# The order of three ScalarE steps per head and of five gate products in a gated-delta-rule stage

## The chip, the cores and the metric

The kernel runs on one core of a Trainium2 chip. The metric is the device time of one execution in microseconds (us). The profile is of one such execution, taken by the hardware profiler; its times are us from the start of the span unless ns stands beside them. Engines: PE is TensorE's matmul, PEld its weight load, DVE VectorE, ACT ScalarE, POOL GpSimd, SP SyncE, which issues nearly all DMAs.

## What is computed

The program is two transformer blocks on 512 tokens of width 1024: a gated delta-rule mixer with an MLP, then a mixer of sparse and latent attention. The change lies in the first mixer alone. Cut to what matters there:

```
proj = h @ w_in                        # q, k, v, z of 8 heads x 128, gates b and a
q, k, v = silu(causal_conv(proj_qkv))  # 4 taps
q, k = l2_normalize(q), l2_normalize(k)
lower = strict_tril(k_beta @ k.T) * decay          # per chunk
sol = solve(lower + I, [v * beta, k_beta * exp(gc)])
for each chunk: v_new = u - w @ state
                o = q_dec @ state + attn @ v_new
                state = state * gl + k_dec.T @ v_new
o = o * rsqrt(mean(o * o) + eps) * norm_w * silu(z)
y = o.reshape(S, 1024) @ w_out
```

## The kernel before

Each engine has its own instruction stream, written out by hand in a fixed order; engines meet at semaphores only. An engine that waits holds up everything behind it in its stream, and nothing is reordered.

Every projection is cut into units of 128 output columns (`k0`, `q0`, `v0`, `z0` and so on, in the order of `DN_ORDER`: the gates, all k, q0, v0, all z, then q1, v1, q2, ...). A unit is 24 matmuls of 128x128 by 512 (L2251), because weights and inputs are split into a high and a low half and three of the four products are kept. The high half of a weight is written by ACT (`split_hi`, L743), the low half by POOL (`split_lo`, L1240, a subtraction of two SBUF tensors), both into a ring of four slots. Two PSUM banks take the units in turn, so a unit starts only when the unit two before it has been read (`consumed`): a z unit when its gate product stands (`z_silu`, L1536).

**The inversion.** The diagonal 32x32 blocks of the lower triangles are inverted by DVE in 31 steps (`j` from 0 to 30), each a product (L1549) and a subtraction (L1552). PE runs the z units meanwhile; ACT takes the tanh of each (`z_tanh`, L849). After certain steps DVE forms a gate product `z_silu(h)`; five stand in the loop, three behind it. `level_32a` (L2436) then begins to put the blocks together.

**The delta stage** has one turn of a loop for each head h, four chunks each, and prepares head g = h + 1 on the way (`ahead`). The projections of later heads fill PE between the small steps: 48 matmuls to a head, q and v of a head further on; the output projection of the finished heads takes the fillers' place from the turn h = 6 on. The names of the steps near the end of a turn:

- PE: `qk_products(g)` (L2483), `q_sums(g)` (L2491, sums of the squares of q), fillers, `v_rows(g)` (L2498, turns v), six fillers, then `v_new(g, 0)` of the next turn (L2512, reads `vbeta`), four fillers, `level_32a` (L2436).
- ACT: `q_squares(g)` (L797), `next_split` (L743, the high half of a weight two heads on), `conv_tanh(v g)` (L784, tanh of the values), `out_hi(h - 1)` (L903, the high half `ahi` of the output of the head before, from `gf`), `o_squares` of chunks 2 and 3 (L899, row sums into `osum`), `parts`.
- DVE: `silu2(v g)` (L1472, `vT` from `th` and `acc`), `out_rows`, `attention(g)`, `out_base(h)` (L1644, `obase` from `osum` and `qeps`, 128x4), `q_norm(g)` (L1599), `v_side(g)` (L1611, writes `vbeta`), `base_turned` (L1572), `decay_min`.
- POOL: the low half of q's weights, `out_low(h - 1)` (L1290, `alo`), the low half of v's weights (`next_split`, L1240), `out_power(h)` (L1294).

The tiles `osum`, `qeps`, `obase`, `th`, `acc`, `stage`, `whi` and `wlo` lie in SBUF; the products `ps` in PSUM. Of the waits that matter here, `out_base` is the one that isn't plain from the names:

```
dve.wait_ge(s["o_sq"], h * 4 + 4)      # out_base: all four o_squares of head h
pe.wait_ge(s["vb_ready"], h + 1)       # v_new: v_side of its head
```

Of the kernel before, what the change touches and what calls it, by code (L numbers as in the profile page):

```python
# [154 lines left out]
def build(nc, A, out, const_cols, const2_cols):  # L155
# [3 lines left out]
    with ctx:  # L159
# [12 lines left out]


        nconst = max(b for _, b in const_cols.values())
        place[0] += -(place[0] + 4 * const_cols["upto"][0]) % 128
        const_at = place[0]
# [80 lines left out]
        assert place[0] <= scratch  # L257
        place[0] = scratch
        const2 = sb("const2", [P, max(b for _, b in const2_cols.values())])
        place[0] += -place[0] % 128  # L260
        K2 = {n: const2[:, a:b] for n, (a, b) in const2_cols.items()}
# [270 lines left out]
        def bank_of_unit(name):  # L532
            return UNIT[name] % 2
# [203 lines left out]
        def _(act):  # L737
            def split_hi(n, slot, cols=P, ks=KT):

                act.wait_ge(w_in[slot], (n - slot) * (16 // RING) + 16)  # L740
                if not isinstance(n, int) or n >= RING:
                    act.wait_ge(s["w_used"], n - RING + 1)
                act.activation(whi[:, slot, 0:ks, 0:cols], stage[:, slot, 0:ks, 0:cols], ACT.Copy).then_inc(s["w_hi"], 1)  # L743
# [26 lines left out]
            def tap0(name):  # L770

                i, h, n = CONV[name], int(name[1]), UNIT[name]
                act.wait_ge(s["w_used"], n + 1)
                if i >= 2:
                    act.wait_ge(s["seq_ready"], i - 1)
                act.activation(acc[:, i % 2], ps[:, bank_of_unit(name), :], ACT.Copy,  # L776
                               scale=convw[:, 9 + "qkv".index(name[0]), h:h + 1]).then_inc(s["conv0"], 1)

            def conv_tanh(name):
                i = CONV[name]  # L780
                act.wait_ge(s["conv1"], i * 3 + 3)
                if i:
                    act.wait_ge(s["seq_ready"], i)
                act.activation(th[:, :], acc[:, i % 2], ACT.Tanh, scale=0.5).then_inc(s["tanh"], 1)  # L784
# [9 lines left out]
            def q_squares(h):  # L794
                act.wait_ge(s["seq_ready"], CONV[f"q{h}"] + 1)
                act.wait_ge(s["qss_ps"], h) if h else act.wait_ge(s["k_sq"], CH * H)
                act.activation(sq[:, :], qT[:, h % 2], ACT.Square).then_inc(s["q_sq"], 1)  # L797

            def next_split(name):
                n = UNIT[name] + RING  # L800
                split_hi(n, n % RING)
# [56 lines left out]
            def decay_t(g):  # L858
                act.wait_ge(s["dmin"], (g + 1) * CH)
                act.activation(dec[:, g % 2], dec[:, g % 2], ACT.Exp).then_inc(s["dexp"], 1)  # L860

            def turned_32(g):
                act.wait_ge(s["l32_ps"], g + 1)
                act.activation(turned32[0:M32, :, :].rearrange("p c (b o l) -> p (c b) o l", o=2, l=32)[:, :, 1, :],
                               ps[0:M32, 4, 0:CH * 64].rearrange("p (b l) -> p b l", l=32), ACT.Copy).then_inc(s["l32_ev"], 1)

            def inv_32(g):
                act.wait_ge(s["l32_r"], g + 1)
                act.wait_ge(s["parts_ready"], g + 1)
                r = ps[:, 6, CH * 64:].rearrange("p (c b l) -> p c b l", b=2, l=32)  # L870
                for b in range(2):
                    rows_ = slice((2 * b + 1) * BLK, (2 * b + 2) * BLK)
                    act.activation(inv[rows_, :, 2 * b * BLK:(2 * b + 1) * BLK], r[2 * b * BLK:(2 * b + 1) * BLK, :, b, :], ACT.Copy, scale=-1.0)\
                        .then_inc(s["l32_inv"], 1)

            def turned_64(g):
                act.wait_ge(s["l64_ps"], g + 1)
                act.activation(turned64[0:64, :, 64:], ps[0:64, 4, 0:CH * 64].rearrange("p (c l) -> p c l", l=64), ACT.Copy)\
                    .then_inc(s["l64_ev"], 1)

            def v_new(h, c):
                act.wait_ge(s["v_ps"], h * 4 + c + 1)
                act.activation(vnew[:, c, :], ps[:, 3, 0:P], ACT.Copy, scale=-1.0 if c else 1.0).then_inc(s["v_ev"], 1)

            def o_first(h, c):
                act.wait_ge(s["o1_ps"], h * 3 + c)
                if c > 1:
                    act.wait_ge(s["o_ready"], h * 4 + c)
                elif h:
                    act.wait_ge(s["o_ready"], h * 4)  # L890
                act.activation(o1[:, :], ps[:, 3, P:2 * P], ACT.Copy, scale=gates[:, h, 1, c:c + 1]).then_inc(s["o1_ev"], 1)

            def o_squares(h, c):
                act.wait_ge(s["o_ready"], h * 4 + c + 1)
                if h * 4 + c:
                    act.wait_ge(s["o_sq"], h * 4 + c)
                if c == 0 and h:
                    act.wait_ge(s["o_base"], h)
                act.activation(ojunk[:, :], onat[:, c, :], ACT.Square, accum_out=osum[:, c:c + 1]).then_inc(s["o_sq"], 1)  # L899

            def out_hi(h):
                act.wait_ge(s["g_f"], h + 1)
                act.activation(ahi[0][:, h], gf[:, :], ACT.Copy).then_inc(s["g_hi"], 1)  # L903
# [27 lines left out]
            for h in range(H):  # L931
                g = h + 1
                ahead = g < H
                v_new(h, 0)
                if ahead:
                    turned_32(g)
                    decay_t(g)
                    tap0(f"q{g}")
                v_new(h, 1)
                if ahead:  # L940
                    inv_32(g)
                o_first(h, 1)
                if ahead:
                    next_split(f"q{g}")
                else:
                    out_hi(h - 1)
                o_squares(h, 0)
                v_new(h, 2)
                if ahead:
                    conv_tanh(f"q{g}")  # L950
                o_first(h, 2)
                if ahead:
                    turned_64(g)
                o_squares(h, 1)
                if ahead:
                    tap0(f"v{g}")
                v_new(h, 3)
                o_first(h, 3)
                if ahead:
                    q_squares(g)  # L960
                    next_split(f"v{g}")
                    conv_tanh(f"v{g}")
                    if h:
                        out_hi(h - 1)
                o_squares(h, 2)
                o_squares(h, 3)
                if g + 1 < H:
                    parts(g + 1)
# [452 lines left out]
        def _(dve):  # L1421
# [112 lines left out]
            def z_silu(h):  # L1534
                dve.wait_ge(s["ztanh"], h + 1)
                dve.scalar_tensor_tensor(out=zs[:, h], in0=th[:, :], scalar=1.0, in1=ps[:, bank_of_unit(f"z{h}"), :],  # L1536
                                         op0=ALU.add, op1=ALU.mult).then_inc(s["z_ready"], 1)
# [2 lines left out]
            dve.wait_ge(s["lb_ps"], 2)  # L1540
            dve.wait_ge(s["zeroed"], 9)
            for j in range(BLK - 1):
                if j in (2, 10, 16, 21, 27):
                    z_silu((2, 10, 16, 21, 27).index(j))
                n, m = BLK - 1 - j, j + 1
                product = ps[:, 5, 0:n * m].rearrange("p (r c) -> p r c", c=m)
                if j:
                    dve.wait_ge(s["inv_step"], 2 * j)
                dve.tensor_tensor(product, lower_blocks[:, j + 1:, j:j + 1].broadcast_to([P, n, m]),  # L1549
                                  blocks[:, j:j + 1, 0:m].broadcast_to([P, n, m]), ALU.mult).then_inc(s["inv_step"], 1)  # L1550
                dve.wait_ge(s["inv_step"], 2 * j + 1)
                dve.tensor_tensor(blocks[:, j + 1:, 0:m], blocks[:, j + 1:, 0:m], product, ALU.subtract)\  # L1552
                    .then_inc(s["inv_step"], 1)
# [123 lines left out]
            for h in range(H):  # L1677
                g = h + 1
# [1455 lines left out]
```

## Time and profile before

| | |
|---|---|
| three runs | 1090.21, 1089.91, 1093.22 us (median 1090.21) |
| the profiled execution | 1093.28 us |
| its span, first to last instruction | 1091.5 us |
| busy share | PE 98%, PEld 81%, DVE 56%, ACT 43%, POOL 44% |
| mean granted TensorE clock | 0.993 |

The span is 1.8 us shorter than the profiled execution's own time. A busy share is a mean over the whole program; matmuls overlap in PE's pipeline, so a PE that is busy throughout may still be short of its peak. A clock of 1.00 is 2.4 GHz, 0.50 is 1.2 GHz.

### The profile page before, as it was taken

What the parts mean: (1) busy time and instruction counts of PE and PEld (TensorE: products, weight loads), DVE (VectorE), ACT (ScalarE), POOL (GpSimd) and SP (SyncE); (2) the same over time, 40 slices, a digit from 0 to 9 for tenths busy, and PEclk for the clock granted to TensorE, in tenths of its full rate; (3) what the DMA queues carried; (4) which work ended last, traced back from release to release, by engine and by line L of the source; (5) the groups of instructions that cost most, each with busy time, mean ns of one, the idle gap of its engine ahead of it and who ended that gap; (6) DMA issues with size and microseconds to landing.
All of it is one profiled execution on the core that took longest, in us unless ns stands there. A gap on an engine that the chain in (4) does not pass through costs nothing. (4 is left out here: it accounts for less than half of the span.)

```text
span 1091.5 us, 16275 instructions
## 1 busy us (share of the span) xinstructions
PE 1065.9 (98%) x5659; PEld 879.3 (81%) x5659; DVE 607.3 (56%) x1365; ACT 472.8 (43%) x1057; POOL 483.1 (44%) x276
## 2 busy tenths in 40 slices
PE   7999999999999999999999999999999999989996
PEld 6888888888878888888888888877788888757775
DVE  6777757767647555512122125446956765554667
ACT  6654345566543431531331333343334434454545
POOL 5786322332436775774575575356222122113230
PEclk9999999999999999999999999999999999999999
DMA  7554431211106254344442543514113012000011
GB/s 222 141 131 131 108 96 49 78 55 53 54 17 200 69 174 142 110 159 144 121 154 84 166 149 103 150 30 106 40 39 68 21 39 59 19 11 15 20 64 77
DMA packets 167157, 100.08 MB, mean 92 GB/s; under 512 B 30424, under 2 KB 160812, under 8 KB 166060
## 3 DMA queue, kind: packets, MB, share of 16 engines
q1 hardware_dynamic: 166924, 99.06, 31.3%
q8 instruction: 43, 0.70, 0.3%
q14 instruction: 30, 0.25, 0.1%
q10 hardware_dynamic: 160, 0.07, 0.0%
HBM read 95.69 MB, written 3.16 MB: 91 GB/s over the span
## 5 line engine op out<-in xcount | busy, mean ns | idle before, releaser
L1240 POOL TENSOR_TENSOR wlo<-stage,whi 128x1024 fp32r<-128x1024 f32 (+1 forms) x105 | 273.7, 2611 | 216.7 <-ACT whi L743 216.5
L2251 PE MATMUL ps<-hhi,whi 128*128 128x512 f32 (+1 forms) x728 | 311.1, 427 | 3.0 <-DVE gated L2013 1.9
L2251 PE MATMUL ps<-hhi,wlo 128*128 128x512 f32 (+1 forms) x728 | 294.9, 405 | 0.0
L2251 PE MATMUL ps<-hlo,whi 128*128 128x512 f32 (+1 forms) x728 | 286.1, 397 | 0.0
L2251 PEld LDWEIGHTS ps<-hhi,whi 128*128 128x128 f32 (+1 forms) x728 | 137.3, 189 | 39.0 <-issue 6.5
L743 ACT ACTIVATE whi<-stage 128x1024 fp32r<-128x1024 f32 x104 | 109.7, 1056 | 120.6 <-PE ps L2251 88.3
L2251 PEld LDWEIGHTS ps<-hhi,wlo 128*128 128x128 f32 (+1 forms) x728 | 137.6, 189 | 30.3 <-issue 6.3
L1338 POOL TENSOR_TENSOR wlo<-stage,whi 128x1024 fp32r<-128x1024 f32 (+3 forms) x40 | 73.4, 1835 | 190.9 <-ACT whi L1030 190.9
L2251 PEld LDWEIGHTS ps<-hlo,whi 128*128 128x128 f32 (+1 forms) x728 | 137.4, 189 | 23.6
L2251 PE MATMUL ps<-ahi,whi 128*128 128x512 f32 x312 | 124.6, 400 | 3.4 <-POOL alo L1290 3.4
L1118 ACT ACTIVATE prob<-ps,aneg 128x128 f32<-128x128 f32 (+1 forms) x96 | 50.6, 528 | 172.6 <-DVE aneg L2044 119.5
L2251 PE MATMUL ps<-ahi,wlo 128*128 128x512 f32 x312 | 122.7, 393 | 0.0
L2251 PE MATMUL ps<-alo,whi 128*128 128x512 f32 x312 | 122.6, 393 | 0.0
L1770 DVE TENSOR_TENSOR hf<-relu 128x512 f32<-128x512 f32 x32 | 27.7, 865 | 112.2 <-ACT relu L1006 108.5
L1776 DVE TENSOR_TENSOR xT<-xT,ps 128x512 f32<-128x512 f32 x32 | 22.0, 688 | 102.7 <-PE ps L2251 102.7
L2251 PEld LDWEIGHTS ps<-ahi,whi 128*128 128x128 f32 x312 | 59.0, 189 | 15.2 <-POOL alo L1290 3.9
L2251 PEld LDWEIGHTS ps<-alo,whi 128*128 128x128 f32 x312 | 58.9, 189 | 11.9
L2251 PEld LDWEIGHTS ps<-ahi,wlo 128*128 128x128 f32 x312 | 59.0, 189 | 10.8
L1465 DVE SCALAR_TENSOR_TENSOR acc<-ps,convw,acc 128x511 f32<-128x511 f32 (+2 forms) x72 | 53.6, 745 | 10.1 <-ACT acc L776 8.6
L1006 ACT ACTIVATE relu<-ps 128x512 f32<-128x512 f32 x32 | 19.1, 598 | 92.6 <-PE ps L2251 92.6
L3038 PEld LDWEIGHTS ps<-v,probT 128*128 128x128 f32 x320 | 45.3, 191 | 5.5 <-issue 0.3
L1320 POOL TENSOR_TENSOR alo<-hf,ahi 128x512 fp32r<-128x512 f32 x32 | 45.3, 1415 | 8.5 <-ACT ahi L1000 8.5
(399 smaller groups left out, 1758.3 us busy)
## 6 DMA issues: line engine op xcount, KB each, us to landing
stage<-dn_w_in SPq DMA_DIRECT2D x32, 512.0 KB, 4.3
stage<-mlp_w_up SPq DMA_DIRECT2D x32, 512.0 KB, 4.6
stage<-mlp_w_down SPq DMA_DIRECT2D x32, 512.0 KB, 4.5
mod_w<-ada_w SPq DMA_DIRECT2D x8, 1536.0 KB, 6.6
stage<-w_in SPq DMA_DIRECT2D x17, 512.0 KB, 3.6
gcrow<-gc_rows SPq DMA_DIRECT2D x16, 256.0 KB, 3.7
stage<-dn_w_out SPq DMA_DIRECT2D x8, 512.0 KB, 3.4
stage<-w_in SPq DMA_DIRECT2D x9, 256.0 KB, 3.1
```

The costliest lines, as they stand in the source:

```text
L743: act.activation(whi[:, slot, 0:ks, 0:cols], stage[:, slot, 0:ks, 0:cols], ACT.Copy).then_inc(s["w_hi"], 1)
L1006: act.activation(relu[:, m % 2], up_bank(q, m), ACT.Relu).then_inc(s["mlp_relu"], 1)
L1118: act.activation(prob[:, i % 2, 0:keys], ps[:, 2 + i % 2, 0:keys], ACT.Exp, scale=SCALE if kind == "nsa" else SCALE_M, bias=aneg[:, i % 2: ...
L1240: pool.tensor_tensor(wlo[:, slot, 0:ks, 0:cols], stage[:, slot, 0:ks, 0:cols], whi[:, slot, 0:ks, 0:cols], ALU.subtract).then_inc(s["w_lo" ...
L1320: pool.tensor_tensor(alo[0][:, m], af[:, m % 2], ahi[0][:, m], ALU.subtract).then_inc(s["mlp_lo"], 1)
L1338: pool.tensor_tensor(wlo[:, n % RING, 0:ks, 0:cols], stage[:, n % RING, 0:ks, 0:cols], whi[:, n % RING, 0:ks, 0:cols], ALU.subtract).then_ ...
L1465: dve.scalar_tensor_tensor(out=a[:, t:T], in0=u[:, 0:T - t], scalar=convw[:, (3 - t) * 3 + seq, h:h + 1], in1=a[:, t:T], op0=ALU.mult, op1 ...
L1770: dve.tensor_tensor(af[:, m % 2], relu[:, m % 2], relu[:, m % 2], ALU.mult).then_inc(s["mlp_f"], 1)
L1776: dve.tensor_tensor(xT[:, m], xT[:, m], ps[:, (U_MLP + m) % 2, :], ALU.add).then_inc(s["res"], 1)
L2251: mm = pe.matmul(bank, w[:, slot, k - ks[0], 0:width], x[:, k], start=(i == 0), stop=(i == len(todo) - 1))
L3038: mm = pe.matmul(ps[:, value_bank(i), 0:DK], probT[:, i % 2, c * P:(c + 1) * P], v, start=(c == 0), stop=(c == qt))
```

## The change

Two orders are written anew; no instruction is added, removed or altered. In the inversion loop the second to the fifth gate product move from the steps 10, 16, 21 and 27 to 5, 11, 16 and 22. In the turn of a head, `out_hi` moves ahead of `q_squares`, and `conv_tanh` ahead of `next_split`.

```
@@ scalar engine, delta stage, turn of head h
                 o_first(h, 3)
                 if ahead:
-                    q_squares(g)
-                    next_split(f"v{g}")
-                    conv_tanh(f"v{g}")
                     if h:
                         out_hi(h - 1)
+                    q_squares(g)
+                    conv_tanh(f"v{g}")
+                    next_split(f"v{g}")
                 o_squares(h, 2)
                 o_squares(h, 3)
@@ vector engine, inversion of the blocks
             for j in range(BLK - 1):
-                if j in (2, 10, 16, 21, 27):
-                    z_silu((2, 10, 16, 21, 27).index(j))
+                if j in (2, 5, 11, 16, 22):
+                    z_silu((2, 5, 11, 16, 22).index(j))
```

How it moves instructions. DVE, inversion steps 4 and 5 (`zs` is the gate product, L1536):

```order
 L1549 TENSOR_TENSOR ps<-ps,blocks 128x135
 L1552 TENSOR_TENSOR blocks<-blocks,ps 128x27x5
+L1536 SCALAR_TENSOR_TENSOR zs<-th,ps 128x512
 L1549 TENSOR_TENSOR ps<-ps,blocks 128x156
 L1552 TENSOR_TENSOR blocks<-blocks,ps 128x26x6
```

The second gate product stands five steps earlier in DVE's stream. The third, ahead of step 11 where the second stood ahead of step 10:

```order
 L1549 TENSOR_TENSOR ps<-ps,blocks 128x220
 L1552 TENSOR_TENSOR blocks<-blocks,ps 128x22x10
-L1536 SCALAR_TENSOR_TENSOR zs<-th,ps 128x512
 L1549 TENSOR_TENSOR ps<-ps,blocks 128x231
 L1552 TENSOR_TENSOR blocks<-blocks,ps 128x21x11
+L1536 SCALAR_TENSOR_TENSOR zs<-th,ps 128x512
 L1549 TENSOR_TENSOR ps<-ps,blocks 128x240
```

So each later gate product stands five steps ahead of its place before; the eight keep their order. ACT, end of a turn of the delta stage for h from 1 to 6 (`ahi` is the high half of the output, `sq` the squares of q, `whi` the weight's high half, `th` the tanh, `ojunk,osum` the squares of the output):

```order
 L883 ACTIVATE vnew<-ps 128x128
 L891 ACTIVATE o_72<-ps,gates 128x128
+L903 ACTIVATE ahi_63<-gf 128x512
 L797 ACTIVATE sq<-qT 128x512
-L743 ACTIVATE whi<-stage 128x1024
-L784 ACTIVATE th<-acc 128x512
-L903 ACTIVATE ahi_63<-gf 128x512
+L784 ACTIVATE th<-acc 128x512
+L743 ACTIVATE whi<-stage 128x1024
 L899 ACTIVATE ojunk,osum<-onat 128x128 x2
```

The weight's high half is now the last of the four, right ahead of the squares of the output; in the turn h = 0, which has no `out_hi`, only it and the tanh change places. The streams of PE, POOL and SP are the same as before.

## Rows read from the trace of the kernel before

**Rows 1.** The page: busy time of PE, share of the span, instructions.
```profile
PE 1065.9 (98%) x5659; PEld 879.3 (81%) x5659; DVE 607.3 (56%) x1365; ACT 472.8 (43%) x1057; POOL 483.1 (44%) x276
```

**Rows 2.** Windows: length, busy PE, PEld, DVE, ACT, POOL, PE clock, DMA share, GB/s.
```profile
161.60:169.97 8.37, 7.32 (x36) 6.08 (x36) 6.41 (x15) 4.99 (x15) 3.38 (x2) 0.80 0.24 63
316.43:321.00 4.57, 2.66 (x14) 1.90 (x13) 0.75 (x1) 2.11 (x3) 1.26 (x1) 1.00 0.00 0
```

**Rows 3.** Timeline, inversion: start us, duration us, instruction, count [idle before it, releaser].
```profile
99.67 0.39 PE L2251 MATMUL ps<-hhi,whi 128*128 128x512 f32 x1
...
100.93 0.30 DVE L1552 TENSOR_TENSOR blocks<-blocks,ps 128x135 f32<-128x135 f32 x1
...
105.80 0.50 PE L2251 MATMUL ps<-hhi,whi 128*128 128x512 f32 x1 [0.53 <-DVE zs L1536]
...
128.19 0.39 PE L2251 MATMUL ps<-hhi,whi 128*128 128x512 f32 x1
...
130.40 1.25 DVE L1572 STREAM_TRANSPOSE invT<-low 32x128 f32<-32x128 f32 x4 [0.70 <-DMA low<-inv_blocks]
...
133.63 0.81 PE L2436 MATMUL ps<-invT,lev 128*96 128x64 f32 x8
```

**Rows 4.** Timeline, end of the turn h = 0.
```profile
161.49 1.04 ACT L743 ACTIVATE whi<-stage 128x1024 fp32r<-128x1024 f32 x1
161.65 1.06 PE L2483 MATMUL ps<-qT,kT 128*128 128x128 f32 x8
...
162.61 2.36 POOL L1240 TENSOR_TENSOR wlo<-stage,whi 128x1024 fp32r<-128x1024 f32 x1 [6.70 <-ACT whi L743]
...
163.09 2.44 DVE L1472 SCALAR_TENSOR_TENSOR vT<-th,acc 128x512 f32<-128x512 f32 x1 [1.46 <-ACT th L784]
...
165.58 0.98 PE L2498 MATMUL ps<-const,vT 128*128 128x128 f32 x4 [1.05 <-DVE vT L1472]
...
168.49 0.63 PE L2512 MATMUL ps<-vbeta,invT 128*128 128x128 f32 x2
```

**Rows 5.** Timeline, end of the turn h = 1, which h = 2 to 5 repeat.
```profile
185.65 1.06 PE L2483 MATMUL ps<-qT,kT 128*128 128x128 f32 x8
...
186.55 0.95 PE L2491 MATMUL ps<-const,sq 128*128 128x1 f32 x8
...
187.48 0.30 ACT L899 ACTIVATE ojunk<-onat 128x128 f32<-128x128 f32 x1
...
188.50 0.47 DVE L1644 SCALAR_TENSOR_TENSOR obase<-osum,qeps 128x4 f32<-128x4 f32 x1
...
189.18 0.69 DVE L1611 TENSOR_TENSOR vbeta<-ps,vgain 128x512 f32<-128x512 f32 x1
...
189.92 0.30 PEld L2512 LDWEIGHTS ps<-vbeta,invT 128*128 128x128 f32 x2 [0.22 <-DVE vbeta L1611]
...
189.97 0.44 PE L2512 MATMUL ps<-vbeta,invT 128*128 128x128 f32 x2
```

**Rows 6.** Single lines (ns least/median/most), and timeline 322 to 336 us.
```profile
L1472 DVE SCALAR_TENSOR_TENSOR vT<-th,acc x8: 692/693/2437, 93.0 to 293.4; 128x512 f32<-128x512 f32 x8
...
L1644 DVE SCALAR_TENSOR_TENSOR obase<-osum,qeps x8: 147/469/471, 166.2 to 313.5; 128x4 f32<-128x4 f32 x8
...
L903 ACT ACTIVATE ahi<-gf x8: 616/619/629, 187.0 to 318.1; 128x512 fp32r<-128x512 f32 x8
...
322.30 16.02 POOL L1240 TENSOR_TENSOR wlo<-stage,whi 128x1024 fp32r<-128x1024 f32 x6 [2.25 <-ACT whi L743]
...
333.63 2.36 DVE L1733 SCALAR_TENSOR_TENSOR cact<-cact,vec 128x8 f32<-128x8 f32 x1
```

**Rows 7.** Timeline, end of the turn h = 6.
```profile
292.00 1.06 PE L2483 MATMUL ps<-qT,kT 128*128 128x128 f32 x8
...
295.32 0.68 PE L2251 MATMUL ps<-ahi,whi 128*128 128x512 f32 x1 [1.48 <-POOL alo L1290]
...
299.55 0.38 PE L2512 MATMUL ps<-vbeta,invT 128*128 128x128 f32 x2
```

## The prediction, made before the changed kernel was run

> **What bounds the kernel now.** I read the page first: PE is busy 98% of the span [rows 1]. With so little idle time a change of order can give back only what PE loses while it waits, or while its clock is low, and it costs whatever new wait it gives PE. So I looked along PE's timeline, in the stretch from the z units to the end of the delta stage, for starts that come later than the usual spacing. Three places answer to the change.
>
> In the inversion, 24 matmuls of an unhindered unit take 133.63 − 128.19 = 5.44 us. The five units z2 to z6 take 128.19 − 99.67 = 28.52, where 5 × 5.44 = 27.20 would do: 1.32 lost, and the row at 105.80 says to whom: DVE's gate product [rows 3].
>
> At the end of the turn h = 0, `v_rows` waits 1.05 for `vT` [rows 4], and the mean granted clock over that stretch is 0.80, so part of it ran at 1.2 GHz [rows 2]. From `qk_products` to the next `v_new` it takes 168.49 − 161.65 = 6.84 [rows 4]; in the turn h = 1, with neither, 189.97 − 185.65 = 4.32 [rows 5]. Lost: 2.52, of which 1.05 is the wait and 1.47 what follows it.
>
> At the end of h = 6 a filler of the output projection waits 1.48 for `alo`. The same stretch takes 299.55 − 292.00 = 7.55 [rows 7]: 3.23 lost, 1.75 of it behind the wait; the matmul that ends the wait lasts 0.68 against 0.50 for the one that ended the wait at 105.80 [rows 3, 7], so the clock was low here too.
>
> The turns h = 1 to 5 have no such loss. But the load of `vbeta` for `v_new` starts right behind its DVE step (189.18 + 0.69 = 189.87, load at 189.92) after waiting 0.22 for it, and the matmul follows at 189.97 [rows 5]. DVE has no slack there: what delays `v_side` delays PE by as much.
>
> **The change, part by part.** *The gate products.* Step 4's subtraction is done by 101.23 [rows 3], so the second product can be ready some 4 us ahead of the start at 105.80 that waits for it now. DVE does the same work in total, so its end is not moved, only PE's five units close up: −1.32. The first place to lose it again is `level_32a(0)`, which needs the transposes that a DMA releases; they end at 130.40 + 1.25 = 131.65 and don't move, while PE would come at 133.63 − 1.32 = 132.31. That is 0.66 to spare, so I take −1.32 whole; the bounds are −1.32 and 0, if a later wait takes all of it.
>
> *The tanh ahead of the weight's high half, h = 0.* The tanh starts at 161.49 instead of behind the 1.04 of the split, so the product for `vT` may start about 162.1, when POOL has nothing to run, and needs 0.69 instead of 2.44 [rows 4, 6]. Both the late tanh and the long `vT` go: −2.52, low clock included.
>
> *The high half of the output first, h = 6.* It moves ahead of three ACT steps, two of about 0.62 and one of 1.04 [rows 4, 6], so `alo` is ready some 2.2 us earlier, more than the 1.48 waited: −3.23. In h = 1 to 5 nobody waits for it: 0. The squares of q come one step of 0.62 later. Counted back from the squares of the output at 187.48 they end no later than 187.48 − 1.04 − 0.62 + 0.2 = 186.0 (0.1 of overlap per step); the sums that read them start at 186.55 [rows 5]. So 0; were that cover gone, it would cost up to 0.62 a head.
>
> *What the weight's high half now stands in front of.* It is the last of the four, ending about 187.48 + 0.10 (steps overlap by 0.10, as the split's does). POOL begins the low half 0.08 behind it (162.61 against 161.49 + 1.04) [rows 4], so at 187.66, and runs 2.36, to 190.02. Before, POOL had `out_low` there, and `out_base` came in as it ended. `out_base` needs the squares of the output, which ACT makes behind the split; it can't be ahead of POOL any more. Is that a wait? The trace has three rows for it. `vT`, made of two SBUF tensors, took 2.44 instead of 0.69 under the very same POOL instruction, and ended at 165.53, so it got going at 164.84, 0.13 before POOL's row ends at 164.97 [rows 4, 6]. A product of only 128x8, two SBUF tensors again, took 2.36 amid a row of POOL's splits [rows 6]. And `out_base` itself has a median of 469 ns against a least of 147 [rows 6]. So a small instruction waits as a large one does.
>
> With that, `out_base` of h = 1 starts at 190.02 − 0.13 = 189.89 and ends at 190.04, against 188.50 + 0.47 = 188.97 now: 1.07 later. `q_norm` and `v_side` stand right behind it (`v_side` 0.21 behind its end), and `v_new` waits for `v_side` without slack [rows 5]. Behind `v_new` stands all the rest of PE; behind `v_side` on DVE stand `base_turned` and `decay_min`, which shift by the same 1.07 as PE does and make no second loss. PE meets the same order in each turn: 5 × 1.07 = +5.35 for h = 1 to 5, and +1.07 for h = 6. For h = 0: tanh at 161.49, split about 162.01 to 163.05, POOL 163.13 to 165.49, `out_base` done 165.51, `v_side` 165.72 to 166.41, `v_new` at 166.51; unhindered it would be 161.65 + 4.32 = 165.97, so +0.54. Bounds of a head's wait: 0 if POOL's instruction doesn't hold `out_base` up, 1.07 as reckoned; I take 1.07, by the row of the 128x8 product, the nearest in kind.
>
> The Trainium skill (SBUF — State Buffer, section Who interferes with whom) states that a DVE instruction with two SBUF inputs and a GpSimd instruction that reads SBUF exclude each other: whichever starts first holds the port for its whole length. It speaks against this change as the rows do. By its letter DVE would start only at POOL's end, 0.13 later than the rows show: 1.20 a head, and 7 × 0.13 = 0.9 more in the sum. The trace agrees but for that tail.
>
> *The sum.* −1.32 − 2.52 + 0.54 − 3.23 + 1.07 + 5.35 = −0.11 us: gains of 7.07 against new waits of 6.96. The profiled execution took 1093.28 in all (span 1091.5 and 1.8 around it), which would become 1093.2.
>
> *To the median.* The profiled execution lies 3.07 above the median run. The two stretches behind the waits, 1.47 and 1.75, make 3.22; if the clock doesn't fall in both in every execution, the median has less to win there. With both falls the median would be 1090.21 − 0.11 = 1090.1, with neither 1090.1 + 3.22 = 1093.3. No row says which; I take the middle, 1090.1 + 1.6 = **1091.7**.
>
> **The rivals.** *No new wait (10%).* `out_base` slips past POOL, or `v_side` has time after all. For it: under h = 1 to 5 now it does slip in between two POOL instructions. Against: there it comes as one of them ends. Then the whole 7.07 is won: 1083.1, or 1086.4 if the median has neither fall.
>
> *The clock falls in the new waits (15%), the other side.* Place: `v_new` at the head of each turn; price: about 1.6 a fall, the mean of 1.47 and 1.75. For it: waits of 1.05 and 1.48 were followed by a low clock. Against: those stood right behind `q_sums`, one-column matmuls; around 316 to 321, where fillers stand ahead of a wait, PE has only 2.66 busy in 4.57 and keeps 1.00 [rows 2], and the new wait has six fillers ahead of it. From the second fall on it decides: 1.5 above the median plus 3.2 passes 3.3. With three falls 1091.7 + 4.8 = 1096.5.
>
> *The gate products give nothing (10%).* Something between `level_32a(0)` and the first `v_new` takes the 1.3 back: 1093.0.
>
> **How the numbers follow.** My forecast, gains eaten by a new wait in every turn, has 65%: 1090.1 to 1093.3 by itself. A change under 0.3%, 3.3 us, can hardly be told from none with this kernel. The range of 1084.5 to 1096.0 leaves out about half of the first rival and half of the second, with a little of the rest. Faster by over 0.3%: all of the first rival and some 4% of other cases, 0.14. Slower: the second rival but for one fall alone, and the upper edge of my own case and of the third, 0.25. The same: 0.61.
>
> **What would show it.** Right: no wait for `zs` at 105.80 and `level_32a(0)` about 1.3 earlier; `vT` at 0.69 in h = 0; no wait for `alo` near 294; `obase` at about 1.5 us in seven heads (190.04 less the 188.50 of its start now), and PE idle about 1.1 ahead of `v_new` in six heads and 0.5 in one, released by `vbeta`. Wrong: `obase` long but PE without that wait; or a clock of 0.50 behind it.

## The result, and the profile after

| | before | after |
|---|---|---|
| median of 22 runs each | 1092.03 us | 1094.53 us |
| least and most | 1089.91, 1095.26 | 1091.39, 1097.79 |
| ratio of the runs | | 1.0018, 95% interval 1.0009 to 1.0026 |
| the profiled execution | 1093.28 | 1092.96 |

The change makes the kernel slower by 0.18%, 2.0 us of 1092 (1.0 to 2.8): less than the 0.3% that was taken as the bound for "the same", yet by its interval no zero. (The two medians lie 2.50 apart, which is inside the interval.) In the profiled execution three terms were won and five turns of the delta stage lost, nearly in balance.

The waits of PE from 92 to 345 us in the kernel after (us in total, times, longest):

```profile
PE ps L2512 <- DVE vbeta L1611: 5.9, 8, 0.9
PE ps L2251 <- POOL alo L1290: 1.9, 1, 1.9
```

The waits for `zs` and `vT`, and the one for `alo` in h = 6, are gone [rows 3, 4, 7]. One for `vbeta` has come in every turn from h = 0 to 6 (the eighth, under 0.2, stands ahead of the loop and was there before); the `alo` wait that is left is the one behind the last head, which neither kernel's order touches. The inversion, by the timeline of the kernel after:

```profile
100.50 0.39 PE L2251 MATMUL ps<-hhi,whi 128*128 128x512 f32 x1
...
101.63 0.68 DVE L1536 SCALAR_TENSOR_TENSOR zs<-th,ps 128x512 f32<-128x512 f32 x1
...
129.61 1.25 DVE L1572 STREAM_TRANSPOSE invT<-low 32x128 f32<-32x128 f32 x4 [0.39 <-DMA low<-inv_blocks]
...
133.14 0.81 PE L2436 MATMUL ps<-invT,lev 128*96 128x64 f32 x8
```

z2 starts 0.83 later than before in this execution, because the front of the program took longer; from there to `level_32a(0)` it is 133.14 − 100.50 = 32.64, where it was 133.63 − 99.67 = 33.96 [rows 3]. 1.32 won. The transposes end at 130.86, well ahead.

The end of the turn h = 0, and then of h = 1, after:

```profile
161.16 1.06 PE L2483 MATMUL ps<-qT,kT 128*128 128x128 f32 x8
161.52 1.04 ACT L743 ACTIVATE whi<-stage 128x1024 fp32r<-128x1024 f32 x1
161.65 0.69 DVE L1472 SCALAR_TENSOR_TENSOR vT<-th,acc 128x512 f32<-128x512 f32 x1 [0.51 <-ACT th L784]
...
162.64 2.39 POOL L1240 TENSOR_TENSOR wlo<-stage,whi 128x1024 fp32r<-128x1024 f32 x1 [7.24 <-ACT whi L743]
...
163.38 1.67 DVE L1644 SCALAR_TENSOR_TENSOR obase<-osum,qeps 128x4 f32<-128x4 f32 x1 [0.24 <-ACT ojunk L899]
...
166.01 0.49 PE L2512 MATMUL ps<-vbeta,invT 128*128 128x128 f32 x2 [0.37 <-DVE vbeta L1611]
```

```profile
182.92 1.06 PE L2483 MATMUL ps<-qT,kT 128*128 128x128 f32 x8
...
183.80 1.04 ACT L743 ACTIVATE whi<-stage 128x1024 fp32r<-128x1024 f32 x1
...
184.92 2.39 POOL L1240 TENSOR_TENSOR wlo<-stage,whi 128x1024 fp32r<-128x1024 f32 x1 [0.71 <-ACT whi L743]
...
185.67 1.66 DVE L1644 SCALAR_TENSOR_TENSOR obase<-osum,qeps 128x4 f32<-128x4 f32 x1
...
187.54 0.69 DVE L1611 TENSOR_TENSOR vbeta<-ps,vgain 128x512 f32<-128x512 f32 x1
...
188.29 0.49 PE L2512 MATMUL ps<-vbeta,invT 128*128 128x128 f32 x2 [0.89 <-DVE vbeta L1611]
```

Read the second fence from top to bottom: ACT's high half, POOL's low half behind it, and under it a product of 128x4 that takes 1.66 instead of 0.47 [rows 5] and ends with POOL's row (187.33 against 187.31). `vbeta` and PE follow. From `qk_products` to `v_new` it is 188.29 − 182.92 = 5.37 here (5.36 or 5.37 in each of the turns 1 to 6) against 4.32 [rows 5], 1.05 lost, and 166.01 − 161.16 = 4.85 in h = 0 against 6.84 [rows 4], 1.99 won. In h = 6:

```profile
294.35 1.06 PE L2483 MATMUL ps<-qT,kT 128*128 128x128 f32 x8
294.36 1.27 POOL L1290 TENSOR_TENSOR alo<-gf,ahi 128x512 fp32r<-128x512 f32 x1 [5.75 <-ACT ahi L903]
...
299.72 0.49 PE L2512 MATMUL ps<-vbeta,invT 128*128 128x128 f32 x2 [0.89 <-DVE vbeta L1611]
```

5.37 against 7.55 [rows 7]: 2.18 won. The sum of the profiled executions over these places is −1.32 − 1.99 − 2.18 + 5 × 1.05 = −0.24, and their times differ by −0.32. That these agree so well is partly luck: elsewhere the clock differs, as windows of the kernel after show (columns as in [rows 2], the seventh the granted clock):

```profile
160.00:170.00 10.00, 9.63 (x67) 8.23 (x66) 8.49 (x19) 7.48 (x20) 3.41 (x2) 1.00 0.25 67
...
311.00:326.00 15.00, 13.09 (x55) 10.25 (x54) 4.99 (x10) 7.45 (x14) 5.57 (x4) 0.89 0.00 0
...
970.00:990.00 20.00, 16.31 (x87) 11.12 (x86) 10.11 (x34) 10.43 (x28) 5.25 (x5) 1.00 0.01 1
```

The clock no longer falls near 165 nor near 295, but it falls near 321, where before it didn't; and it stays up near 981, where before it fell:

```profile
970.00:990.00 20.00, 16.32 (x82) 11.70 (x80) 9.34 (x32) 8.87 (x24) 4.98 (x4) 0.91 0.01 1
```

That last row is the kernel before.

### The profile page after: what moved, and what is told of

Its sections match the earlier page's. It is cut to its first block and busy times, and to the rows that moved or that the text cites. A ratio compares the mean times of both kernels' runs of the same rounds, so it can differ in the third digit from the quotient of the medians.

```text
span 1091.2 us, 16275 instructions
## 1 busy us (share of the span) xinstructions
PE 1062.7 (97%) x5659; PEld 877.3 (80%) x5659; DVE 615.6 (56%) x1365; ACT 472.9 (43%) x1057; POOL 482.5 (44%) x276
```

## The experiments

My theory: POOL's low half of the weights, which ACT's new order starts ahead of the squares of the output, keeps DVE's `out_base` from the second SBUF tensor that it reads, and PE waits for what stands behind. The rivals: the waits come from ACT's order whatever POOL does, the two ACT moves add up independently, or the gate products' gain is taken back. Ratios are to the kernel before, run on the same chip beside each.

**The gate products alone.** The diff to the kernel before:

```
-                if j in (2, 10, 16, 21, 27):
-                    z_silu((2, 10, 16, 21, 27).index(j))
+                if j in (2, 5, 11, 16, 22):
+                    z_silu((2, 5, 11, 16, 22).index(j))
```

> Only the gate products in their new places, ScalarE's order as before. My theory: no wait of PE for zs, the first level_32a about 1.3 us earlier than the 133.63 of before, all of it kept to the end: 1.3 us less than before, ratio 0.9988. The rival, that a wait behind the inversion takes it back: the same level_32a, or the first v_new, at its old time, ratio 1.000. The waits for vT in the turn h = 0 (1.05) and for alo in h = 6 (1.5) stay by both.

Measured: 1091.29 us, ratio 0.9985, interval 0.9969 to 1.0000. The absolute time that I named for `level_32a` was no good measure, since the front of the program isn't equally long in each execution: it stands at 134.00, but z2 starts at 101.18, and 32.82 lie between, 1.14 less than before. The two other waits stayed, as they should:

```profile
PE ps L2251 <- POOL alo L1290: 3.4, 2, 1.9
PE ps L2498 <- DVE vT L1472: 1.0, 1, 1.0
```

The gain reaches the end, as far as the interval can tell (a ratio of 1.000 is its very edge). What I had not expected are its windows around those two waits, and near 318:

```profile
160.00:170.00 10.00, 8.79 (x56) 6.95 (x55) 8.00 (x16) 5.91 (x18) 3.38 (x2) 1.00 0.22 54
292.00:300.00 8.00, 6.53 (x42) 5.66 (x41) 3.59 (x8) 2.31 (x8) 4.57 (x3) 1.00 0.22 64
311.00:326.00 15.00, 13.00 (x51) 9.88 (x51) 7.01 (x8) 6.42 (x11) 7.67 (x5) 0.89 0.09 27
```

The same waits, of 1.05 and 1.47, and the clock stays at 1.00 behind both; it falls near 318 instead. So this trace tells what the two waits cost by themselves:

```profile
162.03 1.06 PE L2483 MATMUL ps<-qT,kT 128*128 128x128 f32 x8
...
167.72 0.49 PE L2512 MATMUL ps<-vbeta,invT 128*128 128x128 f32 x2
```

```profile
291.42 1.06 PE L2483 MATMUL ps<-qT,kT 128*128 128x128 f32 x8
...
297.37 0.38 PE L2512 MATMUL ps<-vbeta,invT 128*128 128x128 f32 x2
```

From `qk_products` to `v_new` it is 5.69 in h = 0 and 5.95 in h = 6, where before took 6.84 and 7.55. Against the 4.32 of a turn without a loss, the waits cost 1.37 and 1.63, and the low clock cost before another 1.15 and 1.60.

**The tanh ahead, the high half of the output in its old place.** The diff to the changed kernel:

```
-                    if h:
-                        out_hi(h - 1)
                     q_squares(g)
                     conv_tanh(f"v{g}")
                     next_split(f"v{g}")
+                    if h:
+                        out_hi(h - 1)
```

> As the changed kernel, but the high half of the output (out_hi) back in its old place behind the weight's high half; the tanh stays ahead of it. My theory: POOL has out_low ahead of the low half of the weights again, so obase takes 0.47 in the turns 1 to 5 and PE doesn't wait for vbeta there; only in h = 0 obase takes about 1.6 and PE waits about 0.4. The wait for alo in h = 6 is back (about 1.5). Time: 1.8 to 3.3 us under before (the second where the clock falls behind the waits of before), ratio 0.997 to 0.9985. The rival, that the wait for vbeta comes from ScalarE's work ahead of the squares of the output whatever POOL does: obase late and PE waiting 0.9 in each turn as in the changed kernel.

Measured: 1090.22 us, ratio 0.9982, interval 0.9968 to 0.9996. Its waits, and the turn h = 1:

```profile
PE ps L2251 <- POOL alo L1290: 3.4, 2, 1.9
PE ps L2512 <- DVE vbeta L1611: 0.5, 2, 0.4
```

```profile
184.59 1.29 POOL L1290 TENSOR_TENSOR alo<-gf,ahi 128x512 fp32r<-128x512 f32 x1 [7.74 <-ACT ahi L903]
185.33 0.56 DVE L1644 SCALAR_TENSOR_TENSOR obase<-osum,qeps 128x4 f32<-128x4 f32 x1 [0.76 <-ACT ojunk L899]
185.82 2.41 POOL L1240 TENSOR_TENSOR wlo<-stage,whi 128x1024 fp32r<-128x1024 f32 x1
```

With `out_low` back between, `out_base` gets in between two POOL instructions and the waits of the turns 1 to 6 are gone, though ACT makes the squares no earlier (the last of them starts 2.31 behind `qk_products` here and in the changed kernel). Only that of h = 0 (0.4) is left. By its trace this is the useful half of the ACT change; by time it can't be told from the gate products alone, whose interval overlaps with this one.

**The small tile in PSUM.** Every order as in the changed kernel; for heads 0 to 5 `qeps` lies in a PSUM bank that nobody uses at that time:

```
+            def eps_at(g):
+                return ps[:, 5, 2 * P:2 * P + CH] if g < H - 2 else qeps[:, :]
-                dve.tensor_scalar(qeps[:, :], ps[:, 4, ...], ...)
+                dve.tensor_scalar(eps_at(g), ps[:, 4, ...], ...)
-                dve.scalar_tensor_tensor(out=obase[:, :], in0=osum[:, :], ..., in1=qeps[:, :],
+                dve.scalar_tensor_tensor(out=obase[:, :], in0=osum[:, :], ..., in1=eps_at(h),
```

> The changed kernel's order on every engine, but for heads 0 to 5 the small tile qeps lies in PSUM (bank 5), so that out_base reads one tensor from SBUF and one from PSUM. My theory, that POOL's subtraction holds up a VectorE step only when that step reads two SBUF tensors: obase takes about 0.2 instead of 1.66 in six heads, though POOL runs as before, and PE's wait of 0.9 for vbeta goes in the turns 1 to 6 and stays in turn 7. Time about 6 us under the changed kernel: 2.8 to 6.0 under before, ratio 0.9945 to 0.9975. The rival, that the step is late because its squares are late or that any VectorE step waits behind POOL: obase at 1.6 still, the six waits stay, ratio about 1.002.

Measured: 1088.19 us, ratio 0.9960, interval 0.9947 to 0.9973. The line `out_base` (L1647 here), with least, median and most in ns, then the turn h = 1, and the two waits that PE has left:

```profile
L1647 DVE SCALAR_TENSOR_TENSOR obase<-osum,ps x6: 157/158/159, 162.1 to 268.7; 128x4 f32<-128x4 f32 x6
L1647 DVE SCALAR_TENSOR_TENSOR obase<-osum,qeps x2: 164/910/1655, 290.0 to 306.7; 128x4 f32<-128x4 f32 x2
```

```profile
183.05 2.39 POOL L1240 TENSOR_TENSOR wlo<-stage,whi 128x1024 fp32r<-128x1024 f32 x1 [0.71 <-ACT whi L743]
...
183.80 0.16 DVE L1647 SCALAR_TENSOR_TENSOR obase<-osum,ps 128x4 f32<-128x4 f32 x1
```

```profile
PE ps L2254 <- POOL alo L1290: 1.9, 1, 1.9
PE ps L2515 <- DVE vbeta L1614: 1.0, 2, 0.9
```

This decides it. No instruction changed its place, and POOL's row runs over the product as in the changed kernel; the six products that read PSUM for one operand take 158 ns, the one that still reads two SBUF tensors under POOL takes 1655, and PE waits 0.9 for that one alone (the other wait, under 0.2, is the one ahead of the loop). So POOL holds up a product that reads two SBUF tensors; ACT's order only decides what POOL runs at that time.

**The low half out of the way.** The diff to the changed kernel, on ACT and on POOL:

```
                     tap0(f"v{g}")
+                    next_split(f"v{g}")
                 v_new(h, 3)
...
                     conv_tanh(f"v{g}")
-                    next_split(f"v{g}")
...
-                if h:
-                    out_low(h - 1)
                 if g < H:
                     next_split(f"v{g}")
+                if h:
+                    out_low(h - 1)
                 out_power(h)
```

> The changed kernel with the high half of v's weight moved on ScalarE to right behind tap0 of the values, where ScalarE idles about 1.9 us before v_new of chunk 3, and its low half moved ahead of out_low on POOL. My theory: POOL is done with it before out_base, obase takes 0.15 to 0.2 in all heads, PE waits for neither vT, alo (h = 6) nor vbeta: 3.9 to 7.1 us under before, ratio 0.9935 to 0.9965. The rival, that the split earlier in the turn holds up something else (qT, the taps, v_new's eviction): a new wait of PE in the middle of the turn, ratio 0.998 or more.

Measured: 1088.94 us, ratio 0.9963, interval 0.9949 to 0.9976. `obase` takes 143 to 164 ns in all eight heads, and of PE's waits only the last `alo` is left, beside 0.2 ahead of the loop:

```profile
L1644 DVE SCALAR_TENSOR_TENSOR obase<-osum,qeps x8: 143/145/164, 162.4 to 305.6; 128x4 f32<-128x4 f32 x8
```

```profile
PE ps L2251 <- POOL alo L1290: 1.9, 1, 1.9
PE ps L2512 <- DVE vbeta L1611: 0.2, 1, 0.2
```

No new wait came up in the middle of the turn. The gain of 4.0 us is at the low end of what I had named: its profile has lost all that the waits cost. From z2 at 99.80 to the `v_new` behind the turn h = 6 at 291.63 it takes 191.83, where before took 299.55 − 99.67 = 199.88 [rows 3, 7], which is 8.05 less. But the two profiled executions, 1093.28 and 1089.09, differ by 4.19 alone: behind that stretch the clock falls near 313 and 702, where before it didn't, and near 975 for longer than near 981 before:

```profile
311.00:326.00 15.00, 13.82 (x54) 11.18 (x55) 10.32 (x8) 8.47 (x12) 12.71 (x6) 0.89 0.38 107
700.00:706.00 6.00, 6.00 (x42) 6.00 (x41) 1.20 (x7) 2.27 (x4) 3.75 (x3) 0.72 0.12 27
970.00:990.00 20.00, 17.18 (x71) 12.18 (x72) 7.91 (x27) 6.71 (x18) 7.51 (x6) 0.83 0.02 7
```

**One exchange on POOL.** The changed kernel with `out_power` ahead of the low half:

```
+                out_power(h)
                 if g < H:
                     next_split(f"v{g}")
-                out_power(h)
```

> The changed kernel with one exchange on POOL: the power of obase ahead of the low half of v's weight, in every turn. My theory: out_base meets an idle POOL and takes 0.15 to 0.2 in all heads, so PE no longer waits 0.9 for vbeta. But the low half then runs about a turn's 2.4 us later and meets decay_min, whose four steps read two SBUF tensors each: they take about 0.8 longer in the turns 0 to 5, the first state of the next turn comes that much later and PE waits some 0.3 to 0.5 there, with another releaser (the state, L1619 or L1617). Time: about 4 us under the changed kernel, ratio to before 0.9955 to 0.9985. The rival, that only the order on ScalarE counts: wait for vbeta as in the changed kernel, ratio 1.002.

Measured: 1087.76 us, ratio 0.9957, interval 0.9941 to 0.9973. The turn h = 1:

```profile
185.05 1.01 POOL L1294 TENSOR_TENSOR orinv<-obase,half_power 128x4 f32<-128x4 f32 x1 [1.70 <-DVE obase L1644]
186.03 2.39 POOL L1240 TENSOR_TENSOR wlo<-stage,whi 128x1024 fp32r<-128x1024 f32 x1
187.52 1.83 DVE L1560 SCALAR_TENSOR_TENSOR dec<-gcrow,gcs,const 128x128 f32<-128x128 f32 x4
...
189.24 0.39 PE L2251 MATMUL ps<-hhi,wlo 128*128 128x512 f32 x1
...
189.69 0.46 PE L2532 MATMUL ps<-vnew,attnT 128*128 128x128 f32 x2
```

The hold moves as named: `decay_min`, two SBUF tensors as well, starts under the low half and takes 1.83 for its four steps, where it takes 1.14 in the kernel before. The matmul of `o_rows` behind it comes 0.45 behind the filler ahead of it where 0.23 is the usual spacing: 0.22 lost there. In all it costs more: from one `qk_products` to the next it is 21.12 for the first pair (160.94 to 182.06) and 21.52 or 21.53 for the five that follow, so 0.41 each, within the 0.3 to 0.5 that I had reckoned, but in five turns and not six; no releaser stands in the profile for it. That the time is at the good end of the forecast has another likely reason: seven of these ten executions have a mean clock of 0.997, while those of before beside them have a median of 0.994. An exchange of one line on POOL undoes nearly all of the new waits.

**The high half of the output first, the tanh behind the weights again.** The diff to the changed kernel:

```
                     q_squares(g)
-                    conv_tanh(f"v{g}")
                     next_split(f"v{g}")
+                    conv_tanh(f"v{g}")
```

> The changed kernel with the tanh behind the weight's high half again, so that of ScalarE's two moves only out_hi ahead of q_squares is left. My theory: POOL has no out_low between ScalarE's high half and its own low half any more, so in the turns 1 to 6 the low half starts before the tanh is done and holds up vT (two SBUF tensors): vT takes about 2.4 there instead of 0.69 and PE waits about 1.7 for it at v_rows, in six turns, besides the 1.05 of the turn 0. Time: 8 to 12 us over before and more where the clock falls, ratio 1.007 to 1.015. The rival, that the two moves add up independently (the out_hi move costs about 1 a turn by itself and the tanh is only worth its wait in the turn 0): ratio 1.003 to 1.005, vT at 0.69 in the turns 1 to 6.

Measured: 1103.51 us, ratio 1.0100, interval 1.0073 to 1.0127. `vT` in this kernel, and PE's wait for it:

```profile
L1472 DVE SCALAR_TENSOR_TENSOR vT<-th,acc x8: 925/2437/2437, 93.3 to 305.0; 128x512 f32<-128x512 f32 x8
```

```profile
PE ps L2498 <- DVE vT L1472: 10.5, 7, 1.6
```

The hold falls on `vT` in seven turns, 1.57 of PE's time in six and 1.05 in one. Behind two of the six, in h = 3 and h = 5, the clock falls (a mean of 0.72 from 234 to 240 and from 282 to 288), and the stretch from `qk_products` to `v_new` takes 7.50 there against 6.21 or 6.22 in the other four. The two ACT moves don't add up independently: moving `out_hi` alone takes away `out_low`, behind which the low half used to wait, and the tanh ahead is then needed in every turn, not only in h = 0.

The kernels with `qeps` in PSUM, with the split early and with POOL's exchange all beat both kernels by 4 us or more (by 2.6 at least, by their intervals against before); the intervals overlap, so which of them is best isn't settled.

## Why the prediction was right

*The forecast* was that new waits eat the gains, 1091.7 us against the median of 1090.21 shown then: +0.14%. Measured: +0.18%, "the same" by the bound of 0.3%, and 1094.53 lies in the range. The median of before, from more runs, is itself 1092.03, or 1.82 above the one that the forecast was added to, and 1094.53 lies above the 1090.1 to 1093.3 that my own case had by itself. So the difference was forecast, and that the absolute time fell into the range is partly luck.

*The terms*, forecast and measured in the profiled execution after:

| term | forecast | measured |
|---|---|---|
| inversion | −1.32 | −1.32 |
| h = 0, old loss less new wait | −1.98 | −1.99 |
| h = 1 to 5, each | +1.07 | +1.05 |
| h = 6, old loss less new wait | −2.16 | −2.18 |
| sum | −0.11 | −0.24 |

*The hold.* That a step of 128x4 waits as long as one of 128x512 was read from three rows of before, and the kernel with `qeps` in PSUM shows the cause. The rule of the Trainium skill (SBUF — State Buffer, section Who interferes with whom), that a DVE instruction with two SBUF inputs and a GpSimd one that reads SBUF exclude each other for a whole instruction, agrees with all six kernels. But for the tail: 184.92 + 2.39 − (185.67 + 1.66 − 0.16) = 0.14 is what DVE gets of the end of POOL's row, so 1.05 a turn and not the 1.20 of the rule's letter.

*The step to the median* is the one that was mis-sized. I took half of the 3.22 behind the two old waits as lost in other executions: −0.11 + 1.6 = +1.5, a choice that no row supported. The half and the 3.22 were both off. By the trace of the gate products alone, the low clock behind them cost 1.15 + 1.60 = 2.75, and the waits by themselves 1.37 and 1.63. With none of the low clock won back, the sum is −1.32 − (1.37 − 0.53) − (1.63 − 1.05) + 5 × 1.05 = +2.5, which is the distance of the medians and lies in the interval of 1.0 to 2.8. This fits, but it is argued, not shown: there is one trace of each kernel. For it speaks that the clock fell about as much after as before: the median of the mean granted clock is 0.995 in the 22 executions after and 0.994 in the 35 of before beside the first experiments, though the profiled execution after has 0.996. The small difference of the two profiled executions, −0.32, is thus not what the change does to the median.

*A reading that didn't hold, without a price.* I had the transposes ahead of `level_32a(0)` stay where they were. They end 130.86 − 100.50 = 30.36 behind the start of z2, where it was 131.65 − 99.67 = 31.98: the spare time grew. And of the two old waits only the one in h = 6 stood right behind `q_sums`; in h = 0 four fillers lie between, so that argument against the rival of the clock was weaker than I wrote.

*The rivals.* "No new wait" is excluded by the waits of PE after. "The clock falls in the new waits" didn't happen in the profiled execution: all seven have 1.00 around them. For the others it isn't shown: four of the 22 took 1097.5 to 1097.8 us with a mean clock of 0.991, and where theirs fell no profile tells. "The gate products give nothing" is refuted in the trace; by time alone it is not, with an interval that ends at 1.0000.

## What to carry to other kernels

When an order on one engine is changed, look at which engine starts earlier because of it, and at what then runs under that: here a step on ACT set POOL free, and POOL held up a DVE product of 512 numbers for 1.5 us. Where two engines exclude each other, a critical small step is freed by giving it a PSUM operand or by letting the long instruction of the other engine start behind it; the second cost one moved line here, the first a few lines and a PSUM bank that was free. And two moves that each remove a wait may need each other: measure them one by one.

## What the runs showed of the hardware

A wait of PE doesn't bring a fall of the clock each time, and one fall came without a wait. The clock fell from 1.00 to 0.50 at these places (us):

| kernel | the clock falls near |
|---|---|
| before | 165, 295, 981 |
| after | 321 |
| gate products alone | 318, 980 |
| tanh ahead, high half in its old place | 315, 977 |
| `qeps` in PSUM | 974 |
| early split | 313, 702, 975 |
| POOL's exchange | 975 |
| high half first, tanh behind | 235, 283, 330 |

All of these but the one near 702 begin in a wait of PE of 0.8 to 1.9 us, or less than 1 us behind its end. But the wait of 1.9 for the last `alo`, which all eight traces have, has a fall behind it in five of them. The waits of 1.05 in h = 0 and 1.48 in h = 6 had one before and none with the gate products alone. Of the six waits of 1.57 for `vT` two had one, of the seven of 0.89 for `vbeta` none. And with the early split PE was busy for all of 6.00 between 700 and 706 while the mean clock there was 0.72. In the trace of before the same stretch has 1.00:

```profile
700.00:706.00 6.00, 6.00 (x34) 5.17 (x34) 2.38 (x1) 1.37 (x3) 2.39 (x1) 1.00 0.40 87
```

What decides it stays open here. The times of one kernel spread with it: the changed kernel took 1097.5 to 1097.8 us where its mean clock was 0.991 and 1091.4 to 1093.4 where it was 0.997; before, beside the first experiments, 1094.9 to 1095.9 and 1089.3 to 1091.9. For a sum it means that a stall's price in one profile, where the clock fell behind it, is not the gain of removing it.
